# A hybrid decoder layer in one launch: index scores of the sample rows beside the prompt's, their top-k between the prompt's late heads, one load for a page's keys and values, states beside softmax

## What was changed

Index keys come in their own layout (64 x tokens) and are loaded two rows to a tile in the projections; their scores stand behind the prompt's index stage:

```diff
@@ pe_phase_a
+                if n == 12:
+                    pe.wait_ge(s_iqz, 1)
+                    pe.transpose(pj[0:64, 1, 2, 8:16], bwt, ident[0:8, 0:8]).then_inc(s_bwt, 1)
             pe.wait_ge(s_ir, len(IDX))
-            pe_blocks(pe, 10, B_OUT - 10)
+            pe.wait_ge(s_far, 16 * 64)
+            for c in range(2):
+                for i in range(4):
+                    pe.matmul(pj[0:64, 1, c], iqz[:, i * 64:i * 64 + 64], ik_pairs[i][:, c * 512:c * 512 + 512],
+                              start=(i == 0), stop=(i == 3))
...
+            for s in range(2):
+                pe.wait_ge(s_split, 11 + s)
+                pe.wait_ge(s_ev, 9 + s)
+                if s == 1:
+                    pe.wait_ge(s_srelu, 1)
+                    for c0, c1 in ((0, 512), (512, 1024), (1024, L)):
+                        ins = pe.matmul(pjf[1][0:72, c0:c1], bwz, E[0:64, 1, c0:c1], start=True, stop=True)
+                    ins.then_inc(s_ssc, 1)
+                    pe.wait_ge(s_sP, 1)
+                products(pe, s, KT, act_hi, act_lo)
+            pe_blocks(pe, 12, B_OUT - 12)
```

The prompt's attention:

```diff
@@ sp_att
+                if t == 1:
+                    sp.dma_start(sg[:, 0], d_z.rearrange("m p t -> p m t")[:, :, T:TT]).then_inc(s_vec, 16)
...
+                    page_loads(sp, 0, range(8))
+            sp.wait_ge(AT["q"], NT)
+            for b in range(2):
+                state_load(sp, b)
@@ pool_att
-            for n in range(N_HEADS):
+            for n in range(0, N_HEADS, 2):
@@ act_att
                 if n >= 3:
                     turned(act, n - 3, 1)
+                    if HEADS[n - 3][0] >= FAR_T:
+                        turned(act, n - 3, 0)
+                if n % 2 == 0 and 2 <= n <= N_HEADS:
+                    w = P * (HEADS[n - 1][0] + 1)
+                    act.wait_ge(AT["r"], n)
+                    act.activation(Pr[:, (n - 1) % 4, 0:w], Pr[:, (n - 1) % 4, 0:w], ACT.Copy, scale=ri[:, n - 1:n]).then_inc(AT["d1"], 1)
@@ dve_att
+            def far_pick(x):
+                if x > 2 * ROUNDS:
+                    return
+                if x:
+                    dve.wait_ge(s_pick, x)
+                if x == 2 * ROUNDS:
+                    ins = dve.tensor_scalar(sP, sP, 2 * BARRED, AWAY, ALU.is_gt, ALU.mult)
+                elif x % 2 == 0:
+                    ins = dve.max(m8b[64:72], sP)
+                else:
+                    ins = dve.match_replace(sP, m8b[64:72], sP, PICKED)
+                ins.then_inc(s_pick, 1)
...
-                if 3 <= n < N_HEADS + 3:
+                if 3 <= n < N_HEADS + 3 and HEADS[n - 3][0] < FAR_T:
                     turned(dve, n - 3, 0)
+                if 16 <= n < 26:
+                    place_q(n - 16)
+                if n >= N_HEADS - 2 * ROUNDS - 1:
+                    far_pick(n - (N_HEADS - 2 * ROUNDS - 1))
```

The sample stage is written anew, with attention and states in one function per engine. A page is one load of 256 KB: its keys already transposed and its values beside them (`cache_kv`, laid out before the launch), 5 of 8 by SP and 3 by ACT; a state is one load and one store. The batch rows go in pairs g, 32 lines each. PE:

```diff
+            pe.wait_ge(AT["m"], N_HEADS)
+            pe.wait_ge(s_qz, 10)
+            keys(0)
...
+            spread(0)
+            spread(1)
+            keys(1)
+            pe.wait_ge(s_pick, 2 * ROUNDS + 1)
+            masked(0)
+            for g in range(NB // 2):
+                if g < NB // 2 - 1:
+                    keys(2 * g + 2)
+                    spread(2 * g + 2)
+                    keys(2 * g + 3)
+                    masked(g + 1)
+                    spread(2 * g + 3)
+                turn(g)
+                values(2 * g)
+                values(2 * g + 1)
```

`keys(b)` is 4 matmuls (stationary: 32 columns of queries; moving: 512 columns of the page's keys); `values(b)` 18 matmuls (stationary: 128x128 of a page's values; moving: 16 columns of probabilities). Loads and the other engines:

```diff
+        def far_pages(eng, b, ks):
+            if b < 4:
+                eng.wait_ge(AT["o"], N_HEADS // 2)
+            else:
+                eng.wait_ge(SA["o"], b - 3)
+            page_loads(eng, b, ks)
@@ act_smp
+            for g in range(NB // 2):
+                store_state(2 * g)
+                if g < NB // 2 - 1:
+                    spread(2 * g + 2)
+                act.wait_ge(SA["nm"], g + 1)
...
+                act.activation(sS[:], rows(g), ACT.Exp, bias=scol[:, 1:2], scale=ATT_SCALE, accum_out=scol[:, 2:3]
+                               ).then_inc(SA["p"], 1)
...
+                high(2 * g + 1)
+                for b in (2 * g + 4, 2 * g + 5):
+                    if b < NB:
+                        far_pages(act, b, ACT_PAGES)
@@ dve_smp
+            for g in range(NB // 2):
+                state(2 * g)
+                largest(g)
+                state(2 * g + 1)
+                normal(g)
+                if g:
+                    gated(g - 1)
```

More of the change, by code:

```diff
@@ L441, in program, with far_keys @@
         IDX = [(t, h) for t in range(2, NT) for h in range(8)]
+        def far_keys(sp, first, end):
+            for x in range(first, end):
+                b, k = x // 8, x % 8
+                v = sp.value_load(pgt[0:1, x:x + 1], min_val=0, max_val=n_phys - 1)
+                sp.dma_start(ik_pairs[b // 2][64 * (b % 2):64 * (b % 2) + 64, k * P:k * P + P],
+                             cache_ik[bass.ds(v, 1)].rearrange("a d s -> d (a s)")).then_inc(s_far, 16)
         def sp_phase_a(sp):
@@ L1290, in turned @@
                 src = pj[:, odd, 2, 0:(x1 - x0) * P].rearrange("p (x t) -> p x t", t=P)
-                if odd:
-                    eng.activation(dst, src, ACT.Copy).then_inc(AT["c1"], 1)
+                if odd or t >= FAR_T:
+                    eng.activation(dst, src, ACT.Copy).then_inc(AT["c%d" % odd], 1)
                 else:
@@ L1574, in pe_sss @@
-        def pe_sss(pe):
-            pe.wait_ge(SA["att"], 1)
+        s_kv = s_xk
+        s_s0 = [sem("s_s0%d" % n) for n in range(3)]
+        s_s1 = [sem("s_s1%d" % n) for n in range(3)]
+        s_mh, s_ml = sem("s_mh"), sem("s_ml")
+        SA = {n: sem("smp_" + n) for n in ("s", "nm", "p", "pn", "pt", "ptc", "o", "att")}
+        SS = {n: sem("sss_" + n) for n in ("dt", "dtc", "e", "ec", "dec", "bx", "bc", "s1", "new", "y", "g", "sq", "ss", "rt", "m")}
+        SP_PAGES, ACT_PAGES = range(0, 5), range(5, 8)
@@ new lines, in state_load, with rows @@
+        def state_load(sp, b):
+            if b >= 3:
+                sp.wait_ge(s_s1[b % 3], 16 * (b // 3))
+                sp.wait_ge(SS["y"], KT * (b - 2))
+            sp.dma_start(St[b % 3][:], state_ssm[b]).then_inc(s_s0[b % 3], 16)
+        def sp_smp(sp):
+            for b in range(1, NB):
+                far_pages(sp, b, SP_PAGES)
+                if b >= 3:
+                    state_load(sp, b - 1)
+            state_load(sp, NB - 1)
+        def rows(g):
+            return pjf[g % 2][0:32, 0:L]
@@ new lines, in largest, with normal @@
+            def largest(g):
+                dve.wait_ge(SA["s"], g + 1)
+                link(dve.tensor_reduce(scol[:, 0:1], rows(g), AX, ALU.max))
+                dve.tensor_scalar(scol[:, 1:2], scol[:, 0:1], -ATT_SCALE, None, ALU.mult).then_inc(SA["nm"], 1)
+            def normal(g):
+                dve.wait_ge(SA["p"], g + 1)
+                link(dve.reciprocal(scol[:, 3:4], scol[:, 2:3]))
+                link(dve.tensor_scalar(sS[:], sS[:], scol[:, 3:4], None, ALU.mult))
+                dve.tensor_scalar(p_own[:, 0:8], own[:, g * 8:g * 8 + 8], sS[:, T:L], None, ALU.mult).then_inc(SA["pn"], 1)
```

550 lines of the change are left out of this document (241 added, 309 removed).

## What the kernel has to compute

```python
isc = relu(einsum('bthd,bsd->bths', iq, ik) * 64 ** -0.5)     # 8 indexer heads
isc = einsum('bths,bth->bts', isc, iw)                        # one score per cached token
top_val, top_idx = top_k(isc, topk)                           # 256 of 1025 keys per row
s = einsum('bthgd,btjhd->bthgj', q, k[top_idx]) * 64 ** -0.5  # 16 heads, 4 kv heads
o = einsum('bthgj,btjhd->bthgd', softmax(s), v[top_idx])
# state-space branch, one step: S = S * exp(dt a) + (dt x) B ;  y = S C + D x
# x + gate * ((sigmoid(g_att) * o + sigmoid(g_ssm) * norm(y * silu(z))) @ w_out), then the MLP
```

## Baseline

| | us |
|---|---|
| median of 3 runs | 2639.26 (2637.18 to 2641.49) |
| profiled execution, its own time | 2638.78 |
| profiled execution, span | 2637.0 |
| busy: PE | 2296.2 (87%) |
| busy: DVE | 1514.0 (57%) |
| busy: ACT | 551.1 (21%) |
| busy: POOL | 936.2 (36%) |

### Profiler output for the unedited kernel

How to read it: one execution, slowest core, us unless ns; L and a number is a source line. 1 busy time by engine, 2 the same in 40 slices (tenths; PEclk the granted TensorE clock), 3 DMA queues, 4 the chain that set the end, 5 groups by cost and what they waited for, 6 DMA issues and landing times.

```text
span 2637.0 us, 34644 instructions
## 1 busy us (share of the span) xinstructions
PE 2296.2 (87%) x13330; PEld 2058.2 (78%) x13330; DVE 1514.0 (57%) x2307; ACT 551.1 (21%) x901; POOL 936.2 (36%) x792
## 2 busy tenths in 40 slices
PE   7998999999999577747889786739999999999995
PEld 3993499999999466635777643339999999999995
DVE  2624457999999677756666439274632333323237
ACT  2213301100133322234444211101200101010003
POOL 1210133333333244338887400252233242424335
PEclk9998999999999788869999958759999999999997
DMA  6114322222221322322211123351201010111122
GB/s 260 47 45 136 143 81 96 96 96 88 88 96 64 99 64 64 80 63 49 41 25 33 42 64 96 107 175 71 97 33 64 32 64 32 50 46 47 48 80 81
DMA packets 138790, 203.20 MB, mean 77 GB/s; under 512 B 20390, under 2 KB 116662, under 8 KB 127158
## 3 DMA queue, kind: packets, MB, share of 16 engines
q1 hardware_dynamic: 109284, 161.00, 19.0%
q10 hardware_dynamic: 29414, 41.08, 4.4%
HBM read 161.05 MB, written 41.13 MB: 77 GB/s over the span
## 4 chain that ended last, share of the span: by engine, by line
PE 38%; DVE 8%; POOL 6%; issue 2%; DMA 1%; ACT 1%; ACTq 1%; SPq 0%; DVEq 0%; POOLq 0%
PE pj L1810 29%; PE px L1245 3%; POOL Pr L1177 3%; DVE sP L833 2%; DVE m8b L832 1%; POOL q_hl L1168 1%; PE pj L1448 1%; DVE Pr L1337 1%; PE pj L1234 1%; PE pj L1467 1%; DMA raw<-in_w_out 1%; DVE S L1655 1%; POOL q_hl L1165 1%; POOL wlo L1767 0%; PE pj L1222 0%
## 5 line engine op out<-in xcount | busy, mean ns | idle before, releaser
L234 PE MATMUL pj<-act_hi,whi 128*128 128x344 f32 x1344 | 430.7, 320 | 4.1 <-POOL wlo L217 2.4
L234 PE MATMUL pj<-act_hi,wlo 128*128 128x344 f32 x1344 | 429.9, 320 | 0.0
L234 PE MATMUL pj<-act_lo,whi 128*128 128x344 f32 x1344 | 429.5, 320 | 0.0
L209 POOL CAST whi<-raw 128x512 fp32r<-128x512 f32 (+2 forms) x100 | 66.7, 692 | 607.3 <-PE pj L234 388.6
L1810 PE MATMUL pj<-ahi,whi 128*128 128x344 f32 x816 | 263.2, 323 | 6.7 <-DVE M L1672 4.7
L1810 PE MATMUL pj<-ahi,wlo 128*128 128x344 f32 x816 | 261.4, 320 | 0.0
L1810 PE MATMUL pj<-alo,whi 128*128 128x344 f32 x816 | 261.0, 320 | 0.0
L234 PEld LDWEIGHTS pj<-act_hi,whi 128*128 128x128 f32 x1344 | 253.2, 188 | 4.5 <-issue 4.5
L234 PEld LDWEIGHTS pj<-act_hi,wlo 128*128 128x128 f32 x1344 | 253.1, 188 | 0.0
L234 PEld LDWEIGHTS pj<-act_lo,whi 128*128 128x128 f32 x1344 | 252.8, 188 | 0.0
L1177 POOL TENSOR_SCALAR Pr<-Pr,ri 128x128 f32<-128x128 f32 (+7 forms) x128 | 221.6, 1739 | 67.4 <-DVE ri L1307 63.7
(11 more groups left out here) (375 smaller groups left out, 4559.3 us busy)
## 6 DMA issues: line engine op xcount, KB each, us to landing
raw<-in_w_in SPq DMA_DIRECT2D x29, 1024.0 KB, 4.8
raw<-in_w_ada SPq DMA_DIRECT2D x24, 1024.0 KB, 4.8
raw<-in_w_up SPq DMA_DIRECT2D x16, 1024.0 KB, 4.8
raw<-in_w_down SPq DMA_DIRECT2D x16, 1024.0 KB, 4.8
scr_g<-O ACTq DMA_DIRECT2D x16, 516.0 KB, 2.7
scr_c<-E ACTq DMA_DIRECT2D x16, 516.0 KB, 2.7
xb<-scr_c SPq DMA_DIRECT2D x8, 1024.0 KB, 5.8
qt<-scr_q SPq DMA_DIRECT2D x32, 256.0 KB, 5.1
```

The lines of the kernel that those rows point to most:

```text
L209: ins = pool.tensor_copy(whi[:, hs, 0:kt, c0:c1], a)
L234: ins = pe.matmul(pj[:, hs, n, 0:W3], w[:, hs, k], a[:, k, c], start=(k == 0 and m == 0), stop=(k == kt - 1 and m == 2))
```

## Forecast, written ahead of the run

TensorE was seen full in projections but low in attention and the sample stage, where an independent 82 us VectorE top-k stood. Sum: 2638.8 - 132 (sample) + 12.4 (index) + 18 (attention) = 2537 us, range 2497 to 2590.

## On the chip

The edit saved 2.3% of the run time.

The changed kernel takes **2578.9 us** (median of 4 runs, 2576.7 to 2579.2) against 2638.2 of the kernel before in the same comparison: ratio 0.977, 95% interval 0.976 to 0.979. I had predicted 2537 with a range of 2497 to 2590. The sign, the range and the three terms' signs hold; the gain is 59 us between these medians, 60 between the profiled executions, where I had 101.

What follows compares the result with a forecast made beforehand.

Steps and rivals of the forecast that it cites:

- Sample stage: From last prompt values to output projection: top-k, page transposes and separate states stage removed; 136 us for 268.5, -132.
- the lean of 6: Sample stage: the midway clock estimate of 134 us lowered by 6 to 128, because scores had risen to the upper level.
- sums, root, gating as before, 8 us: Sample stage, behind the last values: these operations keep their length, 8 us added to 128.
- Attention: Prompt's attention: three edits and small additions together cost +18 us (-15 to +45).
- Part (a): Prompt's attention: from t=4 on ScalarE copies both halves of turned probabilities behind its exponential; 1.0 over 32 pairs, +32.
- Part (b): Prompt's attention: every second scaling goes from GpSimd to ScalarE, cutting TensorE's waits; -16 us (0 to -33).
- Part (c): Prompt's attention: 65 top-k steps on VectorE from head 63 on, 1.25 us each, nearly all in idle time; +1.
- Index stage: Prompt's index stage: VectorE's six small instructions +1.7, TensorE's added products, weighting and wait +10.7; +12.4 us (+6 to +22).
- Rival 2: Sample stage: TensorE at the lower clock level throughout, 171 us instead of 128; time 2580; chance 0.18.
- Rival 3: Sample stage: in-order queues, not TensorE, set the step; +6 to 8 us a step, 2560; chance 0.1.
- rival 4: Prompt's attention: the top-k step joins each head's chain; slower, 2645, needing over 1.6 us a head; chance 0.02.
- 5: Rival: picks not done by the end of the heads, so the sample stage waits; 2545 at most; chance 0.02.

Runs made afterwards that it cites:

- b3: Changed kernel, but GpSimd splits the output blocks after the first only behind the last sample gate and its low part; 2573.8 us, ratio 0.975.
- a2: Changed kernel, but VectorE copies the even halves of the turned probabilities in all t again; 2547.5 us, ratio 0.965.
- a4: Changed kernel, but GpSimd scales the probabilities of every head again and ScalarE none; 2590.0 us, ratio 0.981.
- a3: Changed kernel, but all 65 top-k steps on VectorE stand behind the last head instead of one behind each head; 2656.6 us, ratio 1.007.
- c3: Changed kernel, with ScalarE's copies ahead of the exponential from t=4 on and all 65 top-k steps behind the last head; 2578.4 us, ratio 0.976.
- a1: Changed kernel, but from t=4 on ScalarE copies the even half of the turned probabilities before the odd half; 2555.9 us, ratio 0.967.
- b1: Changed kernel, but from t=4 on ScalarE copies turned probabilities, even half first, ahead of the exponential three heads on; 2510.4 us, ratio 0.951.
- b2: Changed kernel, but sample values go between two rows' keys, and ScalarE issues odd rows' pages behind the exponential; 2570.6 us, ratio 0.973.
- b4: Changed kernel, plus one unused 512-column matmul after every four pages in the sample rows' values; 2640.7 us, ratio 1.001.

## Looking back

### Why the prediction was right in sign and 42 us short

**Sample stage, -132 predicted, -111.7 measured.** The structure held: the top-k is off the path, with its last MAX8 at 1522.7, ahead of the stage; PE sets the steps, and DVE (state of a row 5.15 us for 5.4), POOL and ACT hide beside it. The head up to the first mask took 18 us, as taken. What failed is "as the scores, half of a step, are of the kind that rose, I lean to the upper end": the scores did rise, to 38.1 us for eight rows, but the values took 8.1 in every row, the lower price, 16 over a mean price for eight; and the lean of 6 fell too. Pages cost 10.7 for 8.2. Cheaper than taken were the masks (9.3 in four, for 17.6), nearly all at the upper level; without that luck the miss would be 8 larger. The working itself has two slips: midway between 26.3 and 43.6 a step is 35, not 34, 3 us in three steps, and 9 less 4.1 is 4.9, not 4.5. The second step that failed is "sums, root, gating as before, 8 us": that was the length before, 8.2 from the first group sum, with only the first pair of small operations beside GpSimd's splitting. Now the splitting waits for the values, and all of them meet it: 14.0 us, and 6.6 with the splitting held back (b3).

**Attention, +18 predicted, +36.7 measured.** Part (a) was sized 32; put back alone it is 29.4 (a2), with the place and the once-per-pair of the prediction. Part (b) was sized -16; put back alone it is 12.8 (a4), 10.7 of it in t=0 to 3. Part (c) is what was mis-sized: "at the scores' pace it still starts in time", +1. Taken away from the changed kernel it gives 7.1 (a3), from one whose copies stand first 13.1 (c3). In a2, which has (b) and (c) without (a), t=4 to 7 is still 12.3 over the kernel before, and PE's wait for VectorE's copies 17.5 longer: with the copies on VectorE the steps cost about that, though no run takes them out of a2. The prices of the parts don't add: the three put back singly explain 29.4 - 12.8 + 7.1 = 23.7 of 36.7. I put the other 13 down to (a) and (c) in common, each hidden while the other's queue sets the pair; no run takes both away, so this is argued and not shown.

What I did not see at all is that (a) is a matter of order, not of load. ACT had 117 us of idle time in t=4 to 7. I priced the copies as standing behind the exponential's 1.15 us; they also stand behind its wait for VectorE's maximum (a1, b1). Moving two lines took 68 us.

**Index stage, +12.4 predicted, +14.9 measured.** PE's new products took 7.4 us for 7.7 (from 334.01 to 341.44):

```profile
334.01 1.93 PE L600 MATMUL pj<-ik_far,dtx 128*64 128x512 f32 x4 [1.48 <-ACT E L704]
...
340.93 0.57 PE L604 MATMUL pj<-dtx 128*64 128x1 f32 x8
341.44 0.42 PE L240 MATMUL pj<-act_hi,whi 128*128 128x344 f32 x1
```

By then the stage was already 4.5 us late instead of 1.7: DVE's prelude of 0.2 us an instruction came as foreseen, and beside it the clock from 225 to 260 us was 0.91 for 1.00, so that index scores of 384 columns took 602 ns for 533. The weighting and its wait added 3.3 for 3.0. No run took this part alone. That the sum came so near is partly luck: in the profiles of the eleven other kernels with the same code in this stage the loss is 16 to 24 us against 428.2, from the upper half of my +6 to +22 to just over its end.

**Rivals.** Rival 2's number, 2580, is met by accident: its values were right, its scores and masks were not (a stage of 157 for its 179), and attention made up the difference. Rival 3's queues, 4's slower end and 5 didn't come about; c3 shows rival 4's mechanism alive at 0.2 us a step, far from the 1.6 a head that it needed.

### What to carry to other kernels

An instruction moved to a queue costs what stands ahead of it there, waits included: before you price its duration, ask whose semaphore the instruction in front waits for, and put the operation that is ready first in front. Where several queues run nearly level, remove parts one at a time from the version whose order is right; a part priced in a kernel that another queue limits looks free. Where an engine waits beside work of its own that needs nothing from that wait (page loads and values, b2), put that work into the wait. Where the work of two engines slows each other (GpSimd's splitting and VectorE's small operations, b3), hold one back until the other is through.

### What the runs showed of the hardware

- PE's granted clock stood at the lower level (0.51, 1.2 GHz) over 30.3 us in which PE was busy without a gap (b4), with instructions of 16 and of 512 moving columns mixed; ahead of them it was 1.00 while PE was busy 11.71 of 12.60 us. Values ran at the lower level in all eight rows of the changed kernel, and it rose to the upper (2.4 GHz) in stretches of scores with 32 stationary columns and 512 moving. Which property of the stream decides stays open; in b2 the first 16 value instructions behind scores still ran at the upper level in four rows.
- fp32 instructions with a 128-column load and 16 moving columns were spaced 0.123 us at 2.4 GHz and 0.225 at 1.2 GHz (b2).
- A product of two small VectorE operands, 0.22 us alone, took up to 2.39 beside a GpSimd subtraction of 128x1024, and ended with it.
- Two queues moved 363 GB/s over 15 us at a DMA share of 1.00, page loads of 256 KB with loads and stores of states among them (window below), where the earlier trace rows had led me to some 290 at full share.

```profile
1560.00:1575.00 15.00, 14.10 (x46) 5.62 (x46) 9.20 (x43) 2.64 (x5) 2.60 (x2) 0.80 1.00 363
```
